# Turning the last two weight tiles through DRAM as well, with two sends from ScalarE's queue, and a mean moved by one step

**Profile.** The page is one execution under the profiler, slowest core; times in us unless marked ns, Lnnn a source line. Parts: engine busy times, 40 slices in busy tenths (PEclk is TensorE's granted clock), DMA queues, the critical chain, the costliest instruction groups (busy, mean ns, idle before and its releaser), DMA issues.

```text
span 1188.4 us, 17185 instructions
## 1 busy us (share of the span) xinstructions
PE 1172.8 (99%) x5576; PEld 958.5 (81%) x5576; DVE 691.3 (58%) x1046; ACT 449.6 (38%) x801; POOL 821.4 (69%) x597
## 2 busy tenths in 40 slices
PE   8999999999999999999999999999999999999997
PEld 5887788788878887788888878887888798868886
DVE  6777327733762376687658652565257434749843
ACT  6436423551464146200253463246315632550011
POOL 4787378628862985679749863985498548857781
PEclk9999999999999999999999999999999999999998
DMA  6346734653374337564244383538253815485622
GB/s 235 106 116 183 218 107 116 214 169 124 97 242 140 124 108 258 199 250 158 80 162 133 93 281 99 157 118 255 90 161 115 266 63 159 141 256 221 227 75 71
DMA packets 81933, 189.70 MB, mean 160 GB/s; under 512 B 10080, under 2 KB 34400, under 8 KB 81504
## 3 DMA queue, kind: packets, MB, share of 16 engines
q1 hardware_dynamic: 59088, 144.74, 37.8%
q10 hardware_dynamic: 22800, 44.39, 12.1%
HBM read 134.57 MB, written 37.75 MB: 145 GB/s over the span
## 4 chain that ended last, share of the span: by engine, by line
PE 84%; DVE 4%; ACT 3%; DMA 3%; issue 3%; ACTq 1%; POOL 1%; DVEq 0%; SPq 0%; POOLq 0%
PE proj L1264 47%; PE proj L1373 10%; PE score L1507 4%; PE turn L1507 4%; PE mbank L1437 2%; PE obank L1437 2%; PE obank L1507 2%; PE mbank L1507 2%; DMA big<-big 2%; DVE six L1113 2%; PE proj L1282 1%; PE score L1431 1%; PE score L1430 1%; ACT six L829 1%; ACT six L822 1%
## 5 line engine op out<-in xcount | busy, mean ns | idle before, releaser
L530 POOL TENSOR_TENSOR wl<-raw_w,wh 128x512 fp32r<-128x512 f32 x350 | 496.5, 1439 | 35.5 <-POOL wh L521 31.7
L521 POOL TENSOR_SCALAR wh<-raw_w 128x1024 fp32r<-128x1024 f32 x176 | 215.7, 1226 | 276.1 <-PE proj L1373 98.2
L1264 PE MATMUL proj<-hh,wh 128*128 128x512 f32 x1016 | 401.5, 395 | 0.5 <-DVE big L1199 0.5
L1264 PE MATMUL proj<-hh,wl 128*128 128x512 f32 x1016 | 395.9, 390 | 0.0
L1264 PE MATMUL proj<-hl,wh 128*128 128x512 f32 x1016 | 395.5, 389 | 0.0
L1264 PEld LDWEIGHTS proj<-hh,wh 128*128 128x128 f32 x1016 | 190.8, 188 | 42.6 <-issue 3.2
L1264 PEld LDWEIGHTS proj<-hl,wh 128*128 128x128 f32 x1016 | 190.9, 188 | 40.9 <-issue 1.9
L1264 PEld LDWEIGHTS proj<-hh,wl 128*128 128x128 f32 x1016 | 190.7, 188 | 40.3
L644 ACT ACTIVATE six<-big 128x512 f32<-128x512 f32 x23 | 14.4, 627 | 195.9 <-DVE big L1199 192.4
L1034 DVE TENSOR_TENSOR group<-big,group 128x512 f32<-128x512 f32 x24 | 37.5, 1613 | 72.2 <-ACT big L742 71.9
L829 ACT ACTIVATE six<-six,rs 128x512 f32<-128x512 f32 x96 | 68.0, 716 | 29.9 <-DVE rs L1106 28.9
(11 more groups left out here) (253 smaller groups left out, 1909.7 us busy)
## 6 DMA issues: line engine op xcount, KB each, us to landing
raw_w<-weights SPq DMA_DIRECT2D x174, 512.0 KB, 3.8
big<-turn_scratch SPq DMA_DIRECT2D x160, 128.0 KB, 3.4
gate_scratch<-gstage ACTq DMA_DIRECT2D x48, 256.0 KB, 4.9
turn_scratch<-pair_spare SPq DMA_DIRECT2D x24, 512.0 KB, 3.3
six<-gate_scratch ACTq DMA_DIRECT2D x16, 768.0 KB, 4.7
big<-big ACTq DMA_DIRECT2D x64, 128.0 KB, 3.6
yh<-yh ACTq DMA_DIRECT2D x64, 128.0 KB, 2.4
turn_scratch<-w SPq DMA_DIRECT2D x16, 512.0 KB, 5.1
```

What stands on the lines that cost most here:

```text
L521: pool.tensor_scalar(wh[:, slot, :, :], src, 1.0, 1.0, ALU.mult, ALU.mult).then_inc(pool_high.sem, 1)
L530: ins = pool.tensor_tensor(wl[:, slot, half, :], src[:, half, :], wh[:, slot, half, :].bitcast(F32), ALU.subtract)
L1264: last = pe.matmul(dst, a[:, slot, k, :], b[:, k, :], start=(k == 0 and a is wh and b is hh), stop=(k == KT - 1 and a is wl))
```

**Timings so far.**

| | before |
|---|---|
| time, median of 3 | 1189.3 us |
| profiled execution: its time / its span | 1190.19 us / 1188.4 us |
| TensorE matmul busy | 1172.8 us (99%) |
| VectorE / ScalarE / GpSimd busy | 58% / 38% / 69% |
| DMA, mean over the span | 160 GB/s |
| send of a pair (512 KB), SyncE's queue: issue to landing, median | 3.3 us |
| load of a quarter of a pair (128 KB), SyncE's queue | 3.4 us |
| gate store (256 KB), ScalarE's queue | 4.9 us |
| longest waits of TensorE for the B product's weights | 0.5 us in all, once |

**Task.**

```python
proj = einsum('bsd,dc->bsc', rms_norm(x, norm_g), w_in)   # q, k, v, gates of A, B, C; merge gates
# A: gated linear attention in chunks of 64, both directions; then rms_norm
# B, per head: p = softmax(q k / sqrt(d)) of two halves
w = p[:, :, 0] - lam * p[:, :, 1]
o_b = rms_norm(einsum('bhqk,bhke->bhqe', w, v)) * (1 - lam_init)
# C, per head and pattern: softmax over the keys at i + j * dilation, |j| <= half,
# and the three patterns weighed by softmax(logsumexp of each)
o_c = sum(wts * o_pattern)
y = [o_a, o_b, o_c] * silu(gates)
x = x + (sum(sigmoid(merge) * (y @ w_branch))) @ w_out
```

**Patch.** All 12 units go through VectorE and DRAM, as six pairs. The sends of pairs 4 and 5 are issued by ScalarE behind the scalings of units 10 and 11, and SyncE brings pair 5 back behind pair 4. The transposes on TensorE, their two banks' copies and their semaphores go. VectorE turns unit 10 before it inverts the sum of unit 11. The mean of A's squares stands behind `scores(7)` instead of ahead of it, and the last product waits for a step of ScalarE's chain in place of its last exponential.

```diff
 LAYER_TILES = 1 + NG * NT + 24 + 8
 BRANCH_TILE, OUT_TILE = 1 + NG * NT, 1 + NG * NT + 24
 UNITS = 12
-BY_DRAM = 10
-BY_PE = list(range(BY_DRAM, UNITS))
-PAIRS = BY_DRAM // 2
+PAIRS = UNITS // 2
 PAIR_BUFFERS = 3
+ACT_SENDS = 4
 ROWS_AHEAD = 2 * P + 1
 FILLERS = ["cg", "m0", "m1", "m2", "m3", "m4", "m5"]
 BY_DVE = ["ag", "bg", "cg"]
...
 
         sent = [sig(f"sent{m}", 16) for m in range(PAIRS)]
         back_b = sig("back_b", 2 * 64)
-        back_c = sig("back_c", (PAIRS - 2) * 64)
+        back_c = sig("back_c", 4 * 64)
         swapped = sig("swapped", 2 * 64)
         gstored = [sig(f"gstored{s}", 3 * 16, 16) for s in range(2)]
         x_kept = sig("x_kept", 16)
...
                         if j == 15:
                             send(L * NG + i, 3)
                             bring(L * NG + i, 2)
-                    send(L * NG + i, 4)
                     bring(L * NG + i, 3)
                     bring(L * NG + i, 4)
+                    bring(L * NG + i, 5)
                 for row in range(BRANCH_ROW + RAW, ROWS_LAYER):
                     sp.wait_ge(*split_done.at(L, row - RAW + 1))
                     unit(L, row, arrival(row)[0])
...
                         j = 2 * u if u < 4 else u + 4
                         act.wait_ge(*rs_ready.at(G, u + 1))
                         act.activation(probs[:, j % 4, :], probs[:, j % 4, :], ACT.Copy, scale=rs[:, j:j + 1]).then_inc(scaled.sem, 1)
+
+                    def send_late(m):
+
+                        act.wait_ge(*turned_32.at(G, 2 * m + 2))
+                        act.dma_start(turned_d[m, :, :], pair_buffer(m)[:, :, :].rearrange("p n s -> p (n s)")).then_inc(sent[m].sem, 16)
 
                     tanh_gate(0, "ag")
                     tanh_gate(1, "bg")
...
                     scale(9)
                     exp(15)
                     scale(10)
+                    send_late(4)
                     scale(11)
+                    send_late(5)
                     act.wait_ge(*out_done.at(G, 3))
                     act.activation(sqb[:, :], obank[:, :], ACT.Square).then_inc(sq_done.sem, 1)
                     act.wait_ge(*out_done.at(G, 2))
...
                         if u == 1:
                             silu(2, "cg")
                         turn_32(u)
-                    def turned(u):
-                        dve.wait_ge(*turn_done.at(G, BY_PE.index(u) + 1))
-                        dve.tensor_copy(one_of_pair(wt, u), turn[u % 2][:, :].rearrange("p (k a j) -> p k a j", k=QB, a=4)).then_inc(wt_ready.sem, 1)
-
                     for u in range(4, 10, 2):
                         inverse(u)
                         row_max(u + 6)
                         inverse(u + 1)
                         row_max(u + 7)
-                        if u < BY_DRAM:
-                            turn_32(u)
-                            turn_32(u + 1)
+                        turn_32(u)
+                        turn_32(u + 1)
                         if u == 4:
                             dve.wait_ge(*sq_done.at(G, 1))
                             dve.wait_ge(*sq_high_done.at(G, 1))
                             dve.tensor_tensor(sq_low, mbank[:, :], sq_high.bitcast(F32), ALU.subtract).then_inc(sq_low_done.sem, 1)
                             dve.scalar_tensor_tensor(y[:, i, :], obank[:, :], sc[:, 3:4], sg[:, 0, :], ALU.mult, ALU.mult).then_inc(y_read.sem, 1)
                     inverse(10)
+                    turn_32(10)
                     inverse(11)
+                    turn_32(11)
                     dve.wait_ge(*sq_done.at(G, 2))
                     dve.wait_ge(*sq_high_done.at(G, 2))
                     dve.tensor_tensor(sq_low, sqb[:, :], sq_high.bitcast(F32), ALU.subtract).then_inc(sq_low_done.sem, 1)
                     dve.scalar_tensor_tensor(y[:, NG + i, :], obank[:, :], sc[:, 4:5], sg[:, 1, :], ALU.mult, ALU.mult).then_inc(y_read.sem, 1)
-                    turned(10)
-                    turned(11)
                     dve.wait_ge(*r_done.at(G, 1))
                     dve.wait_ge(*y_read.at(G, 2))
                     grp.did(dve.tensor_tensor(y[:, i, :], y[:, i, :], rr[:, 0, :], ALU.mult))
...
                                 last = pe.matmul(dst, v[:, k, cols], weights[k], start=(k == 0), stop=(k == QB - 1))
                         last.then_inc(out_done.sem, 1)
 
-                    def turn_weights(u):
-                        n = BY_PE.index(u)
-                        pe.wait_ge(*scaled.at(G, u + 1))
-                        if n >= 2:
-                            pe.wait_ge(*wt_ready.at(G, n - 1))
-                        for k in range(QB):
-                            last = pe.transpose(turn[u % 2][:, P * k:P * k + P], probs[:, u % 4, P * k:P * k + P], ident[:, :])
-                        last.then_inc(turn_done.sem, 1)
-
                     def mean_of(dst, n):
                         pe.wait_ge(*sq_low_done.at(G, n))
                         pe.matmul(dst[:, :], mean[:, :], sq_high, start=True, stop=False)
...
                     for p in range(2, 7):
                         scores(p)
                         fill(5)
+                    scores(7)
                     mean_of(mbank, 1)
-                    scores(7)
                     fill(8)
                     pe.wait_ge(*y_read.at(G, 1))
                     pe.wait_ge(*back_b.at(G, 2 * 64))
                     values((in_eighths(obank[:, :]), slice(P, 2 * P), [keys_of(wt, k) for k in range(QB)]))
-                    fill(3)
-                    turn_weights(10)
-                    turn_weights(11)
-                    fill(4)
+                    fill(7)
                     pe.wait_ge(*y_read.at(G, 2))
                     mean_of(obank, 2)
                     fill(7)
                     assert filled == KT * len(FILLERS)
-                    pe.wait_ge(*r_done.at(G, 1))
-                    pe.wait_ge(*back_c.at(G, (PAIRS - 2) * 64))
-                    pe.wait_ge(*wt_ready.at(G, len(BY_PE)))
+                    pe.wait_ge(*act_grp.at(G, 3))
+                    pe.wait_ge(*back_c.at(G, 4 * 64))
                     values((in_eighths(mbank[0:HD, :]), slice(2 * P, 2 * P + HD), [keys_of(wt1, k) for k in range(QB)]),
                            (in_eighths(mbank[HD:P, :]), slice(2 * P + HD, 3 * P), [keys_of(wt, k) for k in range(QB)]))
```

More of the change, by code:

```diff
@@ L267, in build @@
         out_done = sig("out_done", 5)
-        turn_done = sig("turn_done", len(BY_PE))
         act_free = sig("act_free", len(BY_ACT) * NG, 2)
@@ L313, in build @@
         rs_ready = sig("rs_ready", UNITS)
-        turned_32 = sig("turned_32", BY_DRAM)
-        wt_ready = sig("wt_ready", len(BY_PE))
+        turned_32 = sig("turned_32", UNITS)
         y_read = sig("y_read", 3, 1)
@@ L404, in keys_of @@
             return t.rearrange("p k s -> p (k s)").rearrange("p (a k e) -> p a k e", a=8, k=QB)[:, :, k, :]
-        def one_of_pair(t, u):
-            m, n = u % 4 // 2, u % 2
-            return t.rearrange("p k s -> p (k s)").rearrange("p (m a k j n) -> p m n k a j", m=2, a=4, k=QB, n=2)[:, m, n, :, :, :]
         def in_eighths(t):
@@ L435, in send @@
             def send(G, m):
+                assert m < ACT_SENDS
                 sp.wait_ge(*turned_32.at(G, 2 * m + 2))
```

**After the run.** The edit cost 0.84% of the run time.

The changed kernel takes 1200.18 us (median of 4, 1197.62 to 1202.01) against 1189.46 us: ratio 1.0084, 95% interval 1.0071 to 1.0097. It is 0.8% slower, where 0.5% faster was predicted.

The account below looks back on a forecast made before the run. TensorE, busy 99% of the span, was taken to bound the kernel. From 1189.3 us, less 6.3 (transposes) and 1.0 (mean), plus 1.2 (new wait), it forecast 1183.2 us, range 1180.0 to 1190.5.

Parts of the forecast that it names:

- What the change takes away: Eight transposes of units 10 and 11 leave TensorE's queue: 0.79 us per group, 6.3 us less in eight groups.
- The moved mean: First mean no longer waits for the square's low part, 1.7 us in seven groups; 1.0 us counted as gain.
- When the last send goes out: Units 10 and 11 both turned at 121.4 us, estimated from scaling at 118.12; ScalarE then sends the last pair.
- how long the last send takes to land: Last pair's send lands 3.3 to 5 us after issue, at 124.7 to 126.4; weights there at 129.8 to 131.6.
- fits, but barely: Last pair's weights against the last product at about 132 us; 0.15 us new wait per group, 1.2 us in all.
- the order in one queue: Before the change, last loads issued at 127.73 after a 119.92 send, behind other loads; ScalarE's queue should spare pair 4.
- The other side: Late sends share DMA engines with loads; pair 5 lands 1.5 us late per group, 12 us lost, 1194 us; slower: 0.12.

**Why the prediction was wrong.**

**Main cause.** The change sends another 512 KB to DRAM and 512 KB back in every group, in a stretch where the DMA engines were already full (mean share 1.0 from 118 to 128 us). With those bytes cut to an eighth and every wait and issue kept, the changed kernel took 1182.0 us instead of 1200.2 (0.85% below the kernel before on the same chip, instead of 0.84% above), and TensorE's wait ahead of the last product fell from 15.0 to 0.4 us. Bytes that nothing waits for act the same way: two idle copies of 512 KB per group, added to the kernel before, made it 0.83% slower. That is about half of the 1.7% between the changed kernel with and without the bytes.

**What the change takes away: right.** The prediction counted 6.3 us for the eight stretches of transposes on TensorE. Taken away alone, with nothing in their place, they gave 6.2 us (3.6 to 8.9).

**The moved mean: mis-sized.** It was counted at 1.0 us, from a listed wait of 1.7 us less a new one at the next product. Alone it gave 3.1 us (0.26%; 1.3 to 4.8). The list has only the idle time in front of the matmul. The mean's late start also stretched the steps behind it: in the first group 1.09 us from the last matmul ahead of it to the next score matmul, where three steps at the usual 0.23 us are 0.69, and 4.0 us in all eight groups.

**When the last send goes out: right.** 121.4 us was estimated from scaling and turning times; the trace has 121.34.

**The step that failed: how long the last send takes to land.** The last pair of weights is sent to DRAM and brought back by four loads. The prediction let the send land 3.3 us (the median of the whole run) to 5 us after its issue, the loads 3.4 us, and concluded that the new way "fits, but barely", with 0.15 us of new wait per group. In the changed kernel the 16 late sends took 5.7 to 8.0 us. The last load took 5.1 us in the first group; in the other seven the four last loads had medians of 2.8 to 3.7 us, near the 3.4 counted. In the first group the weights were there at 134.3 instead of 129.8 to 131.6 (131.5 by the prediction's own terms), and TensorE, ready at 132.1, waited 1.9 us per group on average (15.0 in eight). A median over the run mixes quiet stretches with the one that matters. The profile before the change had the warning: a send of the same size from SyncE's queue, issued at 119.92 us, was followed by its loads only at 127.73. The prediction put that down to the order in one queue and expected ScalarE's queue to be spared it. But the send itself took 7.8 us to land, and 6.6 to 7.8 us in all eight groups, while the two earlier sends of each group from the same buffer took 2.6 to 5.4; the run's median of 3.3 us comes from those. The two queues share the engines: with 1.5 MB of unrelated weight loads per group taken out of the stretch and from just ahead of it, the same sends, in the same queue, landed in 4.1 us (median), and the kernel took 1178.1 us.

So the sends were no slower than the late send of the kernel before, and even with an eighth of its bytes the last one took 5.8 to 6.7 us. An estimate from these rows, taken over as they are: with the times that the kernel before had in this place (6.6 to 7.8 us for the send, 1.3 until the last load is issued, 2.9 for the load) the weights come 10.8 to 12.0 us after the last send is issued. In the changed kernel TensorE was ready 9.7 to 11.4 us after it, so that alone gives some 8 to 9 us of wait, added up over the eight groups. The prediction could have had that from its own profile; how the 15.0 us divide between a stretch already slow and one made slower by the added bytes was not measured apart.

The Trainium skill (DMA: Bandwidth & Descriptors, Issuing engines are not separate DMA queues) says that transfers started by different engines run on the same 16 DMA engines and interleave; these runs agree (4.1 us instead of 6.5 for sends of one queue when loads of the other were cut). It adds that another issuing engine saves only issue time, usually little. The choice of the queue mattered here for another reason, its order: with both sends put into SyncE's queue, behind loads that wait, the kernel took 1223.4 us.

**A cost that was not in the sum.** Behind a wait of 2.48 us in the second group the granted clock of TensorE fell from 1.00 to 0.50 and the next 16 matmuls took 5.35 us in place of 3.65. A wait can cost more than its length.

**The other side was named and weighed too low.** The prediction's strongest way to a slower kernel, late sends that share the engines with the loads, with 12 us lost, is what happened, with 15.0 us. A slower kernel got a chance of 0.12.

By spans of single profiled executions: 1188.4 us before; 1180.6 with the change but the bytes of the last pair cut, 7.8 less; 1195.8 with them whole, 15.2 more. Of the 15.2 the wait ahead of the last product is 14.6 (15.0 less 0.4); the half clock adds 1.7, and a wait for ScalarE of 1.6 us that only the run with the bytes cut had goes the other way.

**Two versions beat both kernels.** The mean moved alone, a change of one line, gave a ratio of 0.9974 (0.996 to 0.9989). Turning all units through DRAM with 4.1 us of the next group's projection ahead of the last product, and ScalarE copying the later tiles out earlier, gave 0.9973 (0.9958 to 0.9988). The second shows that the late weights can be covered by work that doesn't need them. It still waits 7.7 us in the two groups that have no next one in their layer; TensorE's transposes kept for those two alone were not tried. Whether the moved mean still pays inside the changed kernel stays open: with it put back the runs spread from 1193.7 to 1205.8 us.

**What to carry to other kernels.**

Before moving work from a full engine to DMA, look at the DMA share of the very stretch where the transfer will run, and take its landing time from a transfer of that stretch, never from a median over the run. Here, where that share was near 1.0, added bytes delayed what the critical product waits for, whichever queue issued them; and behind a wait TensorE's clock can fall to half. The share alone does not give the landing time: with three weight loads cut it still read 0.97 to 0.99, and the sends landed in 4.1 us instead of 6.5. If the bytes must stay, put independent work ahead of the wait, and then look for the engine that was in time only because of the old order.

**What the runs showed of the hardware.**

- Transfers of 32 KB within SBUF took 0.59 us each (median) for SyncE to issue, against 0.43 us for a 128 KB load from DRAM; sixteen of them held its queue for 10.5 us.
- A wait of TensorE of 2.29 us (two idle copies added) and one of 2.48 us (changed kernel, second group) were each followed by a granted clock of 0.50; in the changed kernel a wait of 2.36 us in the first group was not: the 16 matmuls behind it took 3.65 us.
- Where the DMA engines were full at the end of a group, a send of 64 KB, in pieces of 128 bytes, landed hardly faster than one of 512 KB: 5.8 to 6.7 us against 5.7 to 7.2 in the eight groups, both from ScalarE's queue.
